# A transposing DMA for the backward keys of phase 1, with their state products moved, in a bidirectional GLA/gMLP block on eight cores

**Trace summary.** How to read it: one execution, slowest core, us unless ns; L and a number is a source line. 1 busy time by engine, 2 the same in 40 slices (tenths; PEclk the granted TensorE clock), 3 DMA queues, 4 the chain that set the end, 5 groups by cost and what they waited for, 6 DMA issues and landing times.

```text
span 1513.6 us, 29872 instructions; the slowest of 8 cores (1496.7 to 1513.6 us)
## 1 busy us (share of the span) xinstructions
PE 1426.6 (94%) x11324; PEld 1059.9 (70%) x11324; DVE 933.6 (62%) x1348; ACT 831.3 (55%) x1250; POOL 36.4 (2%) x71
## 2 busy tenths in 40 slices
PE   3775999999999999999899999999999999999997
PEld 0453777777777767776677777877778777787776
DVE  1565688888888878877534564445544456444554
ACT  1436577777777777764434544355443554435543
POOL 2100000000000000000000000000000000000000
PEclk9887999999999999999999999999999999999999
DMA  9997355555656523345562443324533244332411
GB/s 291 187 198 186 93 148 163 164 163 175 172 164 163 144 106 112 126 153 195 196 207 76 142 147 107 108 79 140 147 113 125 74 145 147 104 108 83 140 56 57
DMA packets 76405, 212.07 MB, mean 140 GB/s; under 512 B 23328, under 2 KB 23584, under 8 KB 70376
## 3 DMA queue, kind: packets, MB, share of 16 engines
q1 hardware_dynamic: 65000, 189.16, 36.7%
q0 software_dynamic: 11264, 21.01, 10.2%
HBM read 158.52 MB, written 79.18 MB: 157 GB/s over the span
## 4 chain that ended last, share of the span: by engine, by line
PE 86%; DMA 6%; DVE 3%; SPq 1%; issue 1%; ACT 1%; POOL 0%; DVEq 0%; ACTq 0%; POOLq 0%
PE ps L857 30%; PE ps L617 20%; PE ps L850 14%; PE ps L610 13%; DMA W<-w_in 3%; DMA gngT<-gla_norm_gT 2%; DMA W<-w_ada 1%; DVE T L1629 1%; PE ps L873 1%; PE ps L994 1%; PE ps L866 1%; PE ps L639 1%; PE ps L624 1%; PE ps L602 1%; PE ps L646 1%
## 5 line engine op out<-in xcount | busy, mean ns | idle before, releaser
L857 PE MATMUL ps<-hT,W 128*128 128x256 bf16 x2048 | 230.6, 274 | 3.4 <-ACT BB L1225 3.2
L617 PE MATMUL ps<-hT,W 128*128 128x256 bf16 x1952 | 222.9, 274 | 0.4 <-DVE qk L1395 0.4
L857 PEld LDWEIGHTS ps<-hT,W 128*128 128x128 bf16 x2048 | 199.4, 98 | 32.5 <-issue 9.2
L617 PEld LDWEIGHTS ps<-hT,W 128*128 128x128 bf16 x1952 | 191.7, 98 | 27.1 <-issue 0.6
L1722 DVE SCALAR_TENSOR_TENSOR qk<-qk,ps 128x1024 f32<-128x1024 f32 x32 | 39.1, 1222 | 249.2 <-PE ps L857 249.2
L610 PE MATMUL ps<-W,hT 128*128 128x512 bf16 x608 | 137.4, 379 | 1.2 <-ACT G L1056 0.9
L850 PE MATMUL ps<-W,hT 128*128 128x512 bf16 x512 | 115.7, 379 | 0.0
L857 PE MATMUL ps<-Cf,W 128*128 128x256 bf16 x1024 | 114.4, 273 | 0.0
L850 PE MATMUL ps<-W,vb 128*128 128x512 bf16 x480 | 108.5, 379 | 0.0
L857 PEld LDWEIGHTS ps<-Cf,W 128*128 128x128 bf16 x1024 | 100.2, 98 | 11.6
L1210 ACT ACTIVATE al4f<-ps 128x512 bf16<-128x512 f32 x16 | 9.6, 598 | 175.8 <-PE ps L866 175.8
(11 more groups left out here) (206 smaller groups left out, 2470.1 us busy)
## 6 DMA issues: line engine op xcount, KB each, us to landing
xt<-x SPq DMA_DIRECT2D x32, 512.0 KB, 5.1
s_qk<-qk SPq DMA_DIRECT2D x16, 1024.0 KB, 4.6
xt<-s_qk SPq DMA_DIRECT2D x16, 1024.0 KB, 4.9
W<-s_wst SPq DMA_DIRECT2D x6, 2048.0 KB, 10.2
W<-w_ada SPq DMA_DIRECT2D x8, 1024.0 KB, 13.7
s_v<-vb SPq DMA_DIRECT2D x16, 512.0 KB, 3.1
s_pr<-prodT SPq DMA_DIRECT2D x16, 512.0 KB, 3.7
hT<-s_hts SPq DMA_DIRECT2D x16, 512.0 KB, 6.5
```

What stands on the lines that cost most here:

```text
L617: ins = e.matmul(P[pr][:, m * ST:(m + 1) * ST], lhsT=W[:, kc, c0 + m * 128:c0 + (m + 1) * 128], rhs=h[:, kc, :], start=(kc == 0), stop=(kc ...
L857: ins = e.matmul(P[pr][:, m * ST:(m + 1) * ST], lhsT=W[:, kc, c0 + m * 128:c0 + (m + 1) * 128], rhs=h[:, kc, :], start=(kc == 0), stop=(kc ...
```

**Old kernel.**

| | before |
|---|---|
| median of 3 runs | 1517.19 us (1515.22 to 1517.5) |
| the profiled execution, its own time | 1515.11 us |
| its span on the slowest core | 1513.6 us |
| TensorE busy | 1426.6 us (94%) |
| VectorE busy | 933.6 us (62%) |
| ScalarE busy | 831.3 us (55%) |
| share of TensorE in the chain that ended last | 86% |
| granted TensorE clock of that core, mean | 0.982 |
| transposing loads of phase 2 (15), issue to landing | 6.5 us median |

**Task.**

```python
h = rmsnorm(x) * (1 + scale) + shift                  # (B, 2048, 1024)
q, k, v, z_gla, ra_f, ra_b, u, vs, z_gmlp, m_gla, m_gmlp = split(h @ w_in)
# two directions of gated linear attention, in chunks of 64 positions:
k_end = k * exp(b_last - b)                           # b: cumulated log decays
chunk_kv = einsum('bhnsd,bhnsv->bhndv', k_end, v)     # the state products
state = decay * state + chunk_kv                      # scan over the chunks
o = o_forward + o_backward                            # then rmsnorm, times silu(z_gla)
# spatial gating:
vs = layernorm(gelu(vs)); sg = gmlp_ws @ vs + gmlp_bs
y_gmlp = (gelu(u) * sg * silu(z_gmlp)) @ w_br_gmlp
merged = sigmoid(m_gla) * y_gla + sigmoid(m_gmlp) * y_gmlp
out = rmsnorm(x + gate * (merged @ w_out)) * final_g
```

**Modification.** For supertiles 2 to 15 the backward keys, which are stored to `s_qk` in any case, are loaded back transposed by a DMA into the same tile `ktok` (another order of its blocks); supertiles 0 and 1 keep the transposes and the copy. The state product of token half 1 moves from behind the second `Wvs` half to behind the first `Wzm` half, and that of half 0 keeps its place. The first half of `v` moves ahead of `u`. On ScalarE the state copy of half 1 moves from between the two Gelus of `u` to behind `h_evac2`; on VectorE the state's addition and scaling move from behind the first decay to behind the second. The ones for a row sum at the start of phase 1 lie in another tile.

```diff
-        ones32 = Sb[0][:].bitcast(F32)[:, 0:128]
+        ones32 = tmm[1][:, 0:128]
...
+        KB_DMA = 2
...
+        def load_kb(e, q):
+            e.wait_ge(st_qk, 16 * (q + 1))
+            e.wait_ge(p_kv, n_kv(q - 1))
+            e.dma_start_transpose(out=ktokT, in_=qks[st1(q)[1]][:, KB * D:(KB + 1) * D]).then_inc(ld_kt, 16)
...
                 if j >= 1:
                     pr_store(e, j - 1)
+                if KB_DMA <= q < NST:
+                    load_kb(e, q)
...
+            if q >= KB_DMA:
+                e.wait_ge(ld_kt, 16 * (q - KB_DMA + 1))
             for h4 in range(4):
-                ins = e.matmul(P[c][:, h4 * 256:(h4 + 1) * 256], lhsT=ktok[:, k, h4 * 128:(h4 + 1) * 128],
+                m = 4 * k + h4 if q < KB_DMA else 2 * h4 + k
+                ins = e.matmul(P[c][:, h4 * 256:(h4 + 1) * 256], lhsT=ktokT[:, m, :],
...
                 tm(X, Wvs, hq, 0).then_inc(p_vs, 1)
                 if j == 0:
                     pe_rowsum(e)
-                elif q < NST:
-                    pe_kt(e, q)
...
                 tm(X, Wvs, hq, 1).then_inc(p_vs, 1)
                 if j == 0:
                     pe_kt(e, q)
-                if q < NST:
                     e.wait_ge(a_kt, q + 1)
                     e.wait_ge(a_v, 2 * q + 2)
                     pe_kv(e, q, 1)
-                if j == 0:
                     e.wait_ge(ld_wu, 16)
+                elif s < NST:
+                    e.wait_ge(d_sp, 2 * j)
+                    tm(c, Wv, h, 0).then_inc(p_v, 1)
...
                 fm(a, Wu, hq, 512).then_inc(p_u, 1)
-                if j > 0 and s < NST:
-                    e.wait_ge(d_T, n_state(q, 0) + 1)
-                    tm(c, Wv, h, 0).then_inc(p_v, 1)
...
                 fm(X, Wzm, hq, 0).then_inc(p_zm, 1)
+                if j > 0 and q < NST:
+                    if s < NST:
+                        e.wait_ge(a_v, 2 * s + 1)
+                    else:
+                        e.wait_ge(d_sp, 2 * j)
+                    pe_kv(e, q, 1)
...
                 if j > 0 and q < NST and has_kv(q, 1):
-                    e.wait_ge(a_v, 2 * s + 1)
+                    e.wait_ge(d_T, n_state(q, 0) + 1)
                     pe_kv(e, q, 0)
...
                 gelu_vs(j, 0)
-                if 0 < j and q < NST:
-                    act_kt(e, q)
...
                 gelu_u(j, 0)
-                if q < NST:
+                if j == 0:
                     act_state(e, q, 1)
                 gelu_u(j, 1)
...
                     decays(s, 0)
                     if s + 1 < NST:
                         h_evac2(s + 1, (d, b)[s % 2])
+                if j > 0 and q < NST:
+                    act_state(e, q, 1)
+                if s < NST:
                     decays(s, 1)
                     exps(s)
...
                     decay(s, 0)
-                if q < NST:
+                if j == 0:
                     add_T(q, 0)
                     e.wait_ge(d_T, n_state(q, 0) + 1)
                     scale_T(q, 1)
...
                 if s < NST:
                     decay(s, 1)
+                if j > 0 and q < NST:
+                    add_T(q, 0)
+                    e.wait_ge(d_T, n_state(q, 0) + 1)
+                    scale_T(q, 1)
```

More of the change, by code:

```diff
@@ L937, in pe_phase2 @@
                     e.wait_ge(ld_v, 16 * (s + 1))
-                    e.wait_ge(ld_kt, 16 * s)
+                    e.wait_ge(ld_kt, 16 * (NST - KB_DMA + s))
                     e.wait_ge(v_bm, 2 * j + 2)
@@ L1310, in act_phase2 @@
                             e.wait_ge(st_qk, 16 * NST)
-                            e.wait_ge(p_kt, NST)
+                            e.wait_ge(p_kt, KB_DMA)
                         e.activation(out=tl[n][:], in_=P[(d, a)[n]][:, :], func=AF.Tanh, scale=0.5).then_inc(b_ml, 1)
@@ L1503, in k_mults @@
                 if q >= 1:
-                    e.wait_ge(p_kt, q)
+                    e.wait_ge(p_kt, min(q, KB_DMA))
                 mults(q, ((KB, 1, C[1][:, :, 0:64], d_kb),), pr)
```

**After the run.** Slower: a run takes 1.6% more time than it did.

The changed kernel takes 1540.1 us (median, 1536.58 to 1542.91), the kernel before 1515.84 us (1511.87 to 1517.5) beside it. The ratio is 1.0164, interval 1.0149 to 1.0179: slower by 24 to 25 us.

What follows compares the result with a forecast made beforehand. The prediction took phase 1 to be bound by TensorE, with ScalarE close behind. 12 full steps times 1.1 us gave 13 us, the last steps little: 1517 plus 13 is 1530 us, range 1520 to 1541 us.

Steps and rivals of the forecast that it cites:

- The transposes are free, since the second `Wvs` half waits for the first half's Gelu: Between the two `Wvs` products of each step: removing eight transposes (0.61 us) saves nothing, since TensorE then waits there.
- Each step grows by 1.1 us: Phase 1, each of 12 full steps: the later Silu, partly absorbed by slack, adds 1.1 us to a 39.9 us step.
- The Silu comes 1.4 us later, less 0.3 us of slack: ScalarE, each step: later `v` eviction (about 0.4 us) and state copy (1.06 us) delay the Silu; slack absorbs 0.3 us.
- The state addition and scaling, 2.6 us, delay the `q` product by about as much: VectorE, each step: both now precede the eviction of `h`, delaying the `Wqk` product by about 2.6 us.
- The last steps add little: End of phase 1, behind the 12 full steps: little added time, no size given.
- The transposing load should land in time: DMA load of the transposed keys: takes 6.5 us and should land in time.
- The way to the other side: Silu's chain has missed slack and the transposes' 0.61 us leaves all 14 steps: 1509 us; chance of faster 0.12.

**Why the prediction was right in its direction and short in its size.**

The main cause of the measured 24 to 25 us is the new order of the work, not the DMA: the state product of each step moved from behind the second `Wvs` half to behind the first `Wzm` half, and what hangs on it (VectorE's state addition and scaling, ScalarE's state copy) now runs between it and work that TensorE waits for. With the new order kept and all transposes put back on TensorE, steps 3 to 15 took 495.2 us, exactly as with the DMA, against 480.9 us before. Averaged over the cores, the two profiled executions differ by about 26.5 us: 14.3 us in these steps, about 7 us more from the same order in the last steps, 4 to 5 us from a transposing load that came late there, and 1 us in phase 2.

- **The transposes are free, since the second `Wvs` half waits for the first half's Gelu.** Right. In most steps this half starts 5.81 us behind `ra`, the step's first product, in both kernels, within 0.01 us, and putting the transposes back moved the step by nothing (40.99 us both ways). With ScalarE's state copy cut short, the decay products ahead of this half ran 0.44 us earlier, and the half still started at 5.81 us, after a wait of 0.44 us for the Gelu. The Trainium skill, "TensorE: Matmul & The Clock Gate", section "Part 4: PE-mode transpose", states about 275 ns for one transpose of 128x128 in a kernel; the trace of the kernel before has 219 ns for one, and eight overlap within 0.61 us.
- **Each step grows by 1.1 us.** Measured 1.20 us (39.79 to 40.99 us), 14.3 us over the twelve steps where the forecast had 13. All of it stands in front of the `q` product, which starts 1.65 us behind the start of the state product instead of 0.44 us. It waits for VectorE's eviction of `h`, which now runs behind the state addition (1.23 us) and scaling (1.38 us). With this eviction put ahead of the scaling, the `q` product started 0.44 us behind the state product again.
- **The Silu comes 1.4 us later, less 0.3 us of slack**, the chain that carried the sum. On its own chain this was right: the Silu starts 31.85 us behind `ra` instead of 30.49 us, 1.36 us later, and with VectorE's scaling cut to 8 columns per head TensorE waited for the Silu, and the step was 40.86 us, 1.07 us above the kernel before. (The prediction also read 0.45 us from the end of the Silu's first half to the spatial product, where the rows give 0.50 us; its sum does not use it.) But in the changed kernel this is the second of the two chains, not the first. With ScalarE's state copy cut to 8 columns the step did not move (40.99 us); with VectorE's scaling cut it fell by 0.13 us, and with both by 0.51 us, which is all that the shorter scalings gave back. So VectorE's chain ends last and ScalarE's 0.13 us ahead of it.
- **The state addition and scaling, 2.6 us, delay the `q` product by about as much.** The prediction named this second delay and left it out of its sum, without a reason. It is the one that sets the step. Its size is 1.21 us and not 2.6 us: the eviction of `h` starts 28.04 us behind `ra` instead of 26.20 us, and about 0.6 us of that was slack. That the two chains come within 0.13 us of each other is luck, and by it the size of the step came out although the sum was written on the wrong chain.
- **The last steps add little.** This is the step that failed, as a term of the sum: from step 15 to phase 2 the kernel took 103.6 us instead of 92.4 us, 11.2 us more. About 7 us of it is again the order: with every supertile transposed on TensorE this stretch still took 99.5 us. In step 15 nothing is left to evict and TensorE waits 1.26 us for the Silu; in the last step it waits 3.08 us for it, since the whole state chain stands ahead. The reload of `h` is issued behind the store of the state copy, and so later too; TensorE waits 1.09 us for it (core 4), and its next 16 matmuls take 6.47 us instead of 3.62 us in a stretch with a granted clock of 0.58.
- **The transposing load should land in time.** It did in 13 of 14 steps. In the last one the load must first see its own store land, and the store lay behind 4 MB of weight loads for 17.6 us, with the DMA engines 98% busy; the state product waited 4.0 to 7.5 us by core. With supertile 15 alone transposed on TensorE the stretch took 99.1 us, 4.5 us less. The whole kernel's medians differ by 2.8 us and the ratios to the kernel before by 5 us, too little beside their intervals to size it by.

The forecast of 1530 us was 10 us short, and 1540.1 us lies 1 us inside the upper end of its range. Nearly all that is missing is the stretch behind the twelve steps.

The way to the other side (1509 us, if 0.61 us did leave every step) needed the transposes to be on the path; they were not.

**What to carry to other kernels.**

Work that fills a wait costs nothing, so before moving it off an engine look at what the next instruction there waits for: here 96 transposes in twelve steps were worth nothing. Before moving a product later, list what hangs on its result on the other engines and find the first thing that TensorE needs from behind it; where two engines end together, easing one gains only the distance to the other (0.13 us here), and easing one by delaying the other makes it worse (1546.7 us). A reload of something just stored has the store's landing in its path, so look at the step where the queue is fullest, not at the median.

**What was unexpected.**

Four VectorE scalings of 128x8 took 0.87 us where four of 128x256 took 1.38 us: a 32nd of the columns in 63% of the time. And nine of the twelve steps are alike within 0.05 us, and all twelve together within 0.2 us on all eight cores, so that a change of 0.13 us per step is plain in the trace, while the time of the whole kernel varies by 5 us from run to run; the start of the first full step alone varies between cores from 155 to 171 us.
